# The first loads of a hybrid decoder step: input first and in one go, constants and zeros later, four matmuls on zeros ahead

### What does this kernel compute?

```python
def even_mixer(x, buf_a, buf_b, h0, w_in, conv_a_w, conv_b_w, ...):
    z = x @ w_in                                   # (1056, 1024) @ (1024, 2560)
    g_b, g_c, v_a, gate_b, v_b = jnp.split(z, ...)
    u_a, new_buf_a = causal_dwconv(g_c * v_a, buf_a, conv_a_w)
    u_b, new_buf_b = causal_dwconv(v_b, buf_b, conv_b_w, conv_b_b)
    y_lru, h_last = rg_lru(u_b, h0, lru_wa, lru_ba, lru_wx, lru_bx, lru_lambda)
    return jnp.concatenate([g_b * u_a, gelu(gate_b) * y_lru], axis=-1) @ w_out, ...
```

### What was edited?

ACT now issues the whole input as its first instructions, in four loads (chunk 0 in two halves over `k`, chunks 1 and 2), and `evp` behind them. SP begins with the first weight tile; it waits for the whole input before the second. The constants `cst`, `wr`, `brt` go out behind the first group's five tiles. POOL's zeros wait for the fifth tile (`in_w_4`). PE runs four matmuls on `lng` (zeros) into bank 7, where nothing reads the product, and then waits within the first chunk for each half. The waits for the constants move to the mix stage.

```diff
+        HALVES = [slice(0, KD // 2), slice(KD // 2, KD)]
-        def load_input(eng, c):
+        def load_input(eng):
             x = io["xT0"].rearrange("(k p) t -> p k t", p=P)
-            eng.dma_start(xT[:, :, c * CW:(c + 1) * CW], x[:, :, c * CW:(c + 1) * CW]).then_inc(sem("in_x"), 16)
+            for h, name in enumerate(("in_x", "n_in_x0")):
+                eng.dma_start(xT[:, HALVES[h], 0:CW], x[:, HALVES[h], 0:CW]).then_inc(sem(name), 16)
+            for c in range(1, NC):
+                eng.dma_start(xT[:, :, c * CW:(c + 1) * CW], x[:, :, c * CW:(c + 1) * CW]).then_inc(sem(f"n_in_x{c}"), 16)
...
         def sp_even(sp):
-            load_input(sp, 0)
-            sp.wait_ge(sem("even_prep"), 1)
-            with sp.Fori(0, 4) as g:
+            def weights(g):
                 for p, j in enumerate((4, 1, 2, 0, 3)):
                     sp.wait_ge(sem("z_mm"), 1 + g * 15 + 3 * p)
                     if p == 1:
-                        sp.wait_ge(sem("in_x"), 16)
-                        sp.wait_ge(sem("in_w_0"), g * 16 + 16)
+                        sp.wait_ge(sem(f"n_in_x{NC - 1}"), 16)
...
                     if p == 0:
+                        sp.wait_ge(sem("even_prep"), 1)
...
+            weights(0)
+            sp.dma_start(cst[:], io["cst"]).then_inc(sem("in_const"), 16)
+            sp.dma_start(wr[:], ...).then_inc(sem("in_const"), 16)
+            sp.dma_start(brt[:], ...).then_inc(sem("in_const"), 16)
+            with sp.Fori(0, 3) as i:
+                weights(i + 1)
         def pe_even(pe):
             pe.sem_inc(sem("z_mm"), 12)
+            pe.wait_ge(sem("even_prep"), 2)
+            for _ in range(4):
+                nc.tensor.matmul(PS[:, 7, 0:CW], lng[:, 0:P], lng[:, 0:CW], start=True, stop=True)
...
-                        if p == 0:
-                            pe.wait_ge(sem("in_x"), c * 16 + 16)
+                        if p == 0 and c > 0:
+                            pe.wait_ge(sem(f"n_in_x{c}"), 16)
                         pe.wait_ge(sem("z_out"), g * 15 + n + 1)
                         for k in range(KD):
+                            if p == 0 and c == 0 and k % (KD // 2) == 0:
+                                pe.wait_ge(sem("n_in_x0" if k else "in_x"), 16)
...
         def act_even(act, A):
-            for c in range(1, NC):
-                act.wait_ge(sem("in_x"), c * 16)
-                load_input(act, c)
             act.sem_inc(sem("z_out"), 5)
             act.sem_inc(sem("lru_out"), 3)
-            act.wait_ge(sem("in_const"), 64)
-            act.wait_ge(sem("even_prep"), 2)
+            act.wait_ge(sem("in_wo"), 16)
+            act.wait_ge(sem("even_prep"), 3)
...
         def dve_even(dve, D):
-            D(nc.vector.memset(lruw[:, :, :], 0.0))
+            nc.vector.memset(lruw[:, :, :], 0.0).then_inc(sem("even_prep"), 1)
...
-            dve.wait_ge(sem("in_const"), 64)
+            dve.wait_ge(sem("in_wo"), 16)
...
         def pool_even(pool, G):
-            pool.wait_ge(sem("even_prep"), 1)
+            pool.wait_ge(sem("in_w_4"), 16)
+            pool.wait_ge(sem("even_prep"), 2)
...
         def _(act):
+            load_input(act)
+            act.dma_start(evp[:], io["ev_pack"]).then_inc(sem("in_wo"), 16)
```

More of the change, by code:

```diff
@@ L295, in sp_even @@
                                              io[w][bass.ds((g * 2 + h) * 64, 64), :]).then_inc(sem("in_lruw"), 16)
+            weights(0)
+            sp.dma_start(cst[:], io["cst"]).then_inc(sem("in_const"), 16)
+            sp.dma_start(wr[:], io["w_router"].rearrange("(k p) n -> p k n", p=P)).then_inc(sem("in_const"), 16)
+            sp.dma_start(brt[:], io["b_router"].partition_broadcast(P)).then_inc(sem("in_const"), 16)
+            with sp.Fori(0, 3) as i:
+                weights(i + 1)
         def pe_even(pe):
             pe.sem_inc(sem("z_mm"), 12)
+            pe.wait_ge(sem("even_prep"), 2)
+            for _ in range(4):
+                nc.tensor.matmul(PS[:, 7, 0:CW], lng[:, 0:P], lng[:, 0:CW], start=True, stop=True)
             with pe.Fori(0, 4) as g:
@@ L569, in pe_mix @@
             if l == 0:
-                pe.wait_ge(sem("in_wo"), 32)
+                pe.wait_ge(sem("in_const"), 48)
+                pe.wait_ge(sem("in_wo"), 48)
                 pe.wait_ge(sem("z_out"), 5 + 60)
@@ L659, in dve_mix @@
                 dve.sem_inc(sem("m_ps"), 2)
+            dve.wait_ge(sem("in_const"), 48)
             dve.wait_ge(sem("n_in_w"), 64 * l + 32)
@@ L664, in dve_mix @@
                     dve_route(dve, D, l, 0)
-                dve.wait_ge(sem(f"n_in_x{s}"), 96 * l + t // 3 * 16 + 16)
+                dve.wait_ge(sem(f"n_in_x{s}"), 16 + 96 * l + t // 3 * 16 + 16)
                 dve.wait_ge(sem("m_mm"), 9 * l + t + 1)
@@ L1037, in add_up @@
                 s = t % 3
-                pe.wait_ge(sem(f"n_in_x{s}"), 96 * l + 48 + t // 3 * 16 + 16)
+                pe.wait_ge(sem(f"n_in_x{s}"), 16 + 96 * l + 48 + t // 3 * 16 + 16)
                 pe.wait_ge(sem("f_diag"), 9 * l + t + 1)
@@ L1665, in body @@
                 if last:
-                    pe.wait_ge(sem("in_wo"), 64)
+                    pe.wait_ge(sem("in_wo"), 80)
                     pe.wait_ge(sem("a_yt"), 2 + 32)
@@ L1923, in _ @@
                 sp.sem_inc(sem(f"n_out{s}"), 16)
[L1924 to L1927, removed]
             sp_even(sp)
@@ L1960, in _ @@
                 pe.sem_inc(sem(name), 1)
-            pe.wait_ge(sem("in_const"), 64)
             pe_even(pe)
```

### Where does the old version spend its time?

The page is one execution under the profiler, slowest core; times in us unless marked ns, Lnnn a source line. Parts: engine busy times, 40 slices in busy tenths (PEclk is TensorE's granted clock), DMA queues, the critical chain, the costliest instruction groups (busy, mean ns, idle before and its releaser), DMA issues. The chain is left out here.

```text
span 2290.1 us, 51860 instructions
## 1 busy us (share of the span) xinstructions
PE 2108.5 (92%) x21100; PEld 1354.3 (59%) x21100; DVE 967.4 (42%) x1940; ACT 433.3 (19%) x900; POOL 261.9 (11%) x430
## 2 busy tenths in 40 slices
PE   4999999959999998999998998899899599999988
PEld 3666654427777775466555555666444377677753
DVE  1332432452222222649867668344434422222216
ACT  1232320110000001211115544333301100000011
POOL 0000000002222222112010000000000122122212
PEclk9999999969999998999999999899999699999999
DMA  6110305149878853821030001555051568855947
GB/s 227 38 36 20 111 0 213 65 154 366 321 275 338 319 228 124 293 69 32 19 119 7 7 6 33 220 202 206 15 208 63 208 248 324 345 213 193 354 183 294
DMA packets 148634, 383.55 MB, mean 167 GB/s; under 512 B 11592, under 2 KB 71128, under 8 KB 146472
## 3 DMA queue, kind: packets, MB, share of 16 engines
q1 hardware_dynamic: 110160, 276.62, 32.2%
q0 software_dynamic: 16480, 82.77, 9.8%
q10 hardware_dynamic: 21880, 22.55, 2.9%
HBM read 336.89 MB, written 45.00 MB: 167 GB/s over the span
## 5 line engine op out<-in xcount | busy, mean ns | idle before, releaser
L316 PE MATMUL PS<-xT,W 128*128 128x352 f32 x960 | 287.6, 462 | 28.7 <-ACTq L325 28.7
L316 PEld LDWEIGHTS PS<-xT,W 128*128 128x128 f32 x960 | 183.7, 192 | 131.4 <-ACTq L325 28.7
L953 DVE STREAM_TRANSPOSE yst<-yst 128x256 f32<-128x256 f32 x150 | 66.8, 445 | 413.0 <-PE PS L879 407.1
L879 PE MATMUL PS<-xT,yst 128*32 128x256 f32 x3648 | 216.8, 390 | 19.0 <-DVE yst L953 12.1
L511 PE MATMUL PS<-wo,yT 128*128 128x512 f32 x512 | 233.6, 604 | 0.6 <-issue 0.6
L890 PE MATMUL PS<-w,yst 128*32 128x256 f32 x3360 | 203.4, 379 | 3.0 <-DVE yst L968 3.0
L1136 PE MATMUL PS<-xT,W 128*128 128x352 f32 (+1 forms) x672 | 202.6, 464 | 1.2 <-ACT xT L1076 1.2
L879 PEld LDWEIGHTS PS<-xT,yst 128*32 128x32 f32 x3648 | 145.8, 113 | 79.0 <-issue 28.4
L921 ACT ACTIVATE yst<-PS 128x128 f32<-128x128 f32 x150 | 41.6, 278 | 755.3 <-PE PS L879 734.0
L879 PE MATMUL PS<-yT,yst 128*32 128x256 f32 x3072 | 175.9, 379 | 0.8 <-DVE yst L958 0.8
L1136 PEld LDWEIGHTS PS<-xT,W 128*128 128x128 f32 (+1 forms) x672 | 126.3, 189 | 77.0 <-issue 11.1
(11 more groups left out here) (375 smaller groups left out, 2444.7 us busy)
## 6 DMA issues: line engine op xcount, KB each, us to landing
xT<-in_w_exp_in SPq DMA_DIRECT2D x24, 2048.0 KB, 14.6
w<-in_w_exp_out SPq DMA_DIRECT2D x22, 2048.0 KB, 17.2
yT<-in_w_exp_in SPq DMA_DIRECT2D x20, 2048.0 KB, 12.6
wo<-in_w_exp_in SPq DMA_DIRECT2D x20, 2048.0 KB, 14.5
xrn<-in_w_exp_out SPq DMA_DIRECT2D x10, 2048.0 KB, 16.5
yb<-yst ACTq DMA_DIRECT2D x150, 128.0 KB
W<-in_w_in_even SPq DMA_DIRECT2D x20, 512.0 KB, 3.8
xm<-xrn SPq DMA_DIRECT2D x18, 512.0 KB, 2.9
```

The source lines that it names most:

```text
L316: ins = nc.tensor.matmul(PS[:, n % 5, 0:CW], W5[:, p, k, :], xT[:, k, c * CW:(c + 1) * CW], start=(k == 0), stop=(k == KD - 1))
L879: ins = nc.tensor.matmul(PS[q * GR:(q + 1) * GR, 0, 0:2 * P], xtb[:, k, :], w1[s][:, k, q * 2 * P:(q + 1) * 2 * P], start=(k == 0), stop=( ...
L953: nc.vector.transpose(xtb[:, :, :].rearrange("p k t -> p (k t)"), gx[n]).then_inc(sem(u + "xtb"), 1)
```

### How fast was the old version?

| | us |
|---|---|
| three runs | 2291.3, 2289.36, 2289.78 |
| median | 2289.78 |
| span of the profiled execution, first to last instruction | 2290.1 |
| PE busy in it | 2108.5 (92%) |
| DVE, ACT, POOL busy | 967.4, 433.3, 261.9 |
| PE idle before its first matmul | 28.7 |

### What happened to the run time?

Run time went down by 0.92%.

| | before | after |
|---|---|---|
| runs, us | 2291.3, 2289.36, 2289.78, 2292.05 | 2271.84, 2266.94, 2275.68, 2269.42 |
| median, us | 2290.54 | 2270.63 |
| profiled execution: span, us | 2290.1 | 2270.0 |
| mean granted clock in it | 0.964 | 0.967 |

The changed kernel takes 0.9908 of the time before, with an interval of 0.9891 to 0.9926: 19.9 us less by the medians, 20.1 by the spans of the two profiled executions. The prediction of 2273.7 us, faster with 0.95, was right in sign and kind, and 3.1 us too high; the measured median lies in the range of 2266 to 2278.

The account below looks back on a forecast made before the run. PE's first wait of 28.7 us, a chain of transfers ending in ACT's queue, was taken as the bound. Starting at 12.6 takes 16.1 us off the 2290.1 span, so 2273.7 us in the median; range 2266.0 to 2278.0.

Parts of the forecast that it names:

- The first wait carries the gain: PE's first wait, 28.7 us, is its longest; bringing the first matmul forward moves everything behind it, 16.1 us less.
- The releaser: At PE's start: ACT's queue, held in `evp`'s issue, still lets PE begin, near 12.6 us.
- the first rival: At PE's start: ACT not held, start at 8.6, zeros carry the clock; 22.8 us less, 2267.0; chance 22%.
- The size of the hold: On ACT's queue: `evp`'s issue lasts until chunk 1 is about nine tenths read, 11.6 us.
- The eleven increments: On ACT: eleven other semaphore increments between and before `z_out` cost up to 0.1 us each, 1.0 in all.
- The matmuls on zeros: On PE before its start: four cost 4.7 us beside the loads, free, 3.0 to 7.7; clock gain counted as nothing.
- the sign I had named: In PE's first pass: the first real matmul records run at 0.59 us, half pace.
- What is late next: Behind PE's start: second weight tile issued at 16.5, `evp` landed about 16.8, ACT's first result about 20; no new stop.
- The spread: Over whole runs: a run-to-run spread of 1.9 us, within a forecast good to about 2 us either way.
- The sum: Whole kernel: 16.1 us off the 2290.1 span, giving 2274.0 in the span and 2273.7 in the median.
- the forecast: Whole kernel: ACT held, PE starts at 12.6, no clock gain from zeros, median 2273.7 us; chance 58%.
- the second rival: At PE's start: same start as forecast, but the zeros' clock survives the gap; 18.8 us less, 2271.0; chance 7%.

Follow-up runs that it names:

- e2: Changed kernel with ACT's increment of `z_out` ahead of its five load issues; 2269.71 us, ratio 0.9908.
- e10: Changed kernel with `evp` issued ahead of chunk 2 on ACT, `z_out` still behind all issues; 2270.82 us, one time.
- e3: Changed kernel with POOL's zeros to `yb` no longer held back until the fifth weight tile is in; 2285.10 us, ratio 0.9981.
- e6: Changed kernel with `cst`'s load moved from SP to ACT, between the input and `evp`; 2276.02 us, one time.
- e1: Changed kernel without the four matmuls on zeros; 2273.94 us, ratio 0.992.
- e4: Kernel before the change, with only POOL's zeros made to wait for the fifth weight tile; 2278.92 us, ratio 0.9944.
- e9: Changed kernel with ACT's increment of `z_out` ahead of its loads and no matmuls on zeros; 2263.91 us, one time.
- e11: The changed kernel itself measured again, against the kernel before on one chip; 2272.53 us, ratio 0.9926.
- e5: Changed kernel with SP's constants `cst`, `wr`, `brt` ahead of the first weight tile again; 2281.75 us, one time.
- e12: Changed kernel with `z_out` ahead of ACT's loads and five matmuls on zeros, measured again on one chip; 2268.35 us, ratio 0.9897.
- e7: Changed kernel with eight matmuls on zeros instead of four; 2269.19 us, ratio 0.9917.
- e8: Changed kernel with ACT's increment of `z_out` ahead of its loads and five matmuls on zeros; 2268.22 us, ratio 0.9914.

### Why was the prediction right, and where it was off?

**The first wait carries the gain: right.** Lead after the first pass 19.66 us, at the end 20.1.

**The releaser: right.** ACT's queue, behind a held issue of `evp`, releases PE; e2 and e10 remove that hold and W takes its place. The price of the first rival, 8.6 for W and chunk 0, was near: PE starts at 8.26 in e2, with W and the first half of chunk 0. The second half, issued near 1.25 in the changed kernel, lands 7.8 us later, near 9.1, so loading chunk 0 in halves pays nothing there, where PE starts at 10.04, and lets PE begin ahead of the second half in e2. No run tests the halves by themselves.

**The size of the hold: the term that was off.** "An issue ends when what stands before its predecessor is about nine tenths read" put `evp`'s end at 11.6 and PE's start at 12.6. It ended at 9.14, and PE started at 10.04. By the rule, 1024 + 922 = 1946 rows of ACT's queue would have been read by then; it was 1298. So the predecessor, chunk 2, is handed in while 3072 - 1298 = 1774 rows still stand unread; at chunk 2's own issue it was 2048 - 528 = 1520, in e3 (with POOL's writes) 3072 - 1873 = 1199. In the row of SP's queue that I built on, three tiles stood before the fourth, and 3072 - 1945 = 1127 rows were unread. The third tile's issue, which I named beside it without working it out, doesn't follow the rule: it ended at 29.05, and from 25.35 to then SP's queue had moved

```profile
q1 hardware_dynamic: 1148, 0.57, 57.7%
```

which is all of the first tile and 124 rows of the second, with 2048 - 1148 = 900 unread. So the share read of what stands before the predecessor was no rule. A count of unread rows comes nearer, but it too goes from 900 to 1800 here, and what sets it is open. By the spans the forecast is 4.0 us short (16.1 against 20.1): 2.6 are this term, 1.0 the pace of the first pass, 0.4 what came later. That `evp` is held for chunk 2, not for its own 118 KB, is shown by e6 and e10.

The Trainium skill's "DMA: Bandwidth & Descriptors" (Issuing engines are not separate DMA queues), by which issuing is usually a small cost, stands against the 4.01 us here and the 12.80 in e3: the measurement decides, and on ACT's queue, with much unread work, the issue was what bound PE's start.

**The eleven increments:** 1.0 forecast, 9.14 to 10.04 is 0.9.

**The matmuls on zeros: free, right; their worth, taken as nothing, somewhat short.** They stand at 2.80 to 7.76 (forecast 3.0 to 7.7). (Eight matmuls at full pace, 4.7 us in the prediction, are 16 records of 4.70/17, so 4.4; nothing hangs on it.) The stretches of L332 in the changed kernel (length; PE busy and records; PEld; clock, DMA share, GB/s):

```profile
7.76:10.04 2.28, 0.00 (x1) 0.00 (x1) 1.00 1.09 374
10.04:10.94 0.90, 0.90 (x3) 0.67 (x4) 1.00 1.06 396
10.94:14.36 3.42, 3.42 (x7) 2.01 (x6) 0.50 1.06 397
14.36:19.00 4.64, 4.64 (x17) 2.93 (x17) 1.00 0.63 209
```

Three records at 0.30 us, then seven in 3.42 (those cut by an end of the stretch included), with a granted clock of 0.50 (1.2 GHz), then 0.27 each (2.4 GHz). The zeros had raised the clock, and it was lost after the idle 2.28 us, when PE had already begun. So the sign I had named, first real records at 0.59 us, failed for three records and then came. Half pace lasts 3.42 us instead of the 5.46 of before; half of the difference is 1.02 us, the pace that the first pass gained. From PE's start to the end of the pass it took:

| | idle before the start, us | pass, us |
|---|---|---|
| before, e1, e4, e9: no zeros | all of the start | 17.66, 17.27, 17.40, 17.34 |
| after, e11: four zeros | 2.3, 2.3 | 16.66, 16.66 |
| e6, e3, e5: four zeros | 2.6, 12.9, 10.3 | 17.60, 16.99, 16.44 |
| e2, e10, e12: four or five zeros | 1.0, 1.2, 0.6 | 14.94, 14.94, 14.95 |
| e7, e8: eight, five zeros | 0.6, none | 14.97, 14.88 |

So zeros were worth 2.4 us (17.34 in e9 against 14.94 in e2) in the five runs in which PE was idle for 1.2 us or less behind them, near the price that the forecast had (2.7). In the changed kernel the pass is 1.0 us shorter than before, where I had counted nothing; but the passes behind a longer idle time and those without zeros differ by as much among themselves (16.44 to 17.66), and in e6, with the same four zeros and 2.6 us idle, nothing was left of it. So that 1.0 or e1's 0.6 can't be credited to the zeros for sure.

**What is late next: right.** The second weight tile is issued at 16.36 (forecast 16.5, the moment chunk 2 is in), DVE takes `evp` at 16.69 (16.8), ACT its first result at 19.95 (about 20). POOL's zeros are through by about 42 (the last write is issued near 30.5 and lands 12.1 us later) and not by 37, long before `lngb` at 328.56. Up to 290 us one wait of PE came in behind the start, 0.9 us for ACT's `rr` in the first group (3.7 us in four such waits, before 2.7 in three); the lead at `lngb`, 19.63, doesn't show it.

**The spread: wrong.** I took a run-to-run spread of 1.9 us from three times of before. Four times of the changed kernel span 8.7 us, 2266.94 to 2275.68. The lowest has a mean granted clock of 0.968, the highest 0.960, and the lead in the shown pairs drifts from 16.35 to 22.74 us behind the first stage. Between the shown pairs PE's busy time tells more: for the same number of records it is 3.0 us longer in the changed kernel from `lngb` to near 1000 us (610.80 against 607.84) and 6.7 shorter from there to near 1960 (873.99 against 880.72), which is nearly the whole drift, so the pace moved there and not the waits; the last 2.7 us of drift are idle time. That the pace is the clock after PE's later waits is argued from these, not shown: no run here held the clock still.

**The sum:** 18.66 us of start and 1.0 of pace are 19.66, against 16.1 forecast. In time the truth lies midway between the forecast (2273.7, 58%) and the first rival (2267.0, 22%); in kind it is the forecast, since ACT is held. Nearest in number is the second rival (2271.0, 7%), by luck: it had 16.1 us of start and 2.7 of pace where 18.66 and 1.00 were measured.

### What carries over to other kernels?

An increment that another engine waits for belongs ahead of the issues of the engine that makes it, because an issue can be held for the load before it. Hold bulk writes that nobody needs yet until the first operands are in, and keep loads with small rows off a queue whose next load is urgent, since queues take turns by rows and not by bytes. Matmuls on zeros paid in full here where they ran on until the data were there or up to 1.2 us short of it, so bring the start forward first and size them to it.

### What the hardware did that I had not expected

- An issue is held for the load in front of it: 2.73 us for chunk 2 and 2.80 for `evp` in the same place, with 528 packets moved in both; up to 12.80 us when POOL's writes share the engines.
- Small rows delay a big load, since queues take turns by rows: 737 packets with 0.09 MB on one queue against 744 with 1.01 MB on the other in 3 us, and W landed at 17.9 instead of 8.1.
- The clock can fall after PE has resumed: 1.00 while it ran its first three real records, then 0.50 for 3.42 us of unbroken work.
- The granted-clock column says 1.00 at a first start that runs at half pace (seven records in 3.42 us in e1's row above), while the same pace later is marked 0.50.
